# Query chunks and dense blocks of a hybrid attention kernel taken from the last to the first

### What does this kernel compute?

```python
def reference(x, c, ...):
    h = rmsnorm(x, g_norm) * (1.0 + scale) + shift
    q, k, v, f_logit, z_a, u, z_b, g_a, g_b = split(h @ w_in)
    log_f = log_sigmoid(f_logit + b_f)
    y_a = forgetting_attention(q, k, v, log_f) * silu(z_a)   # causal, 8 heads of 64, F = cumsum(log_f)
    y_b = gelu(s5_ssm(u, ...))                               # complex diagonal state space
    y_b = y_b * sigmoid(y_b @ w_glu + b_glu) * silu(z_b)
    merged = sigmoid(g_a) * (y_a @ w_up_a) + sigmoid(g_b) * (y_b @ w_up_b)
    return rmsnorm(x + gate * (merged @ w_out), g_final)

def forgetting_attention(q, k, v, log_f):
    for i in range(S // 128):
        s = q_i . k[:end_i] * scale + F[q_i] - F[:end_i]     # masked to s <= t
        out_i = softmax(s) @ v[:end_i]
```

### Which lines change?

The chunk at place o of the order is now g = 7 - o, in the tiles, in the loads of queries and keys, and in the dense blocks, which read the matching rows of the normalised input, of x and of the state-space output and write the matching rows of the result. The tuple's first element in the plan, which buffers, stores and transposes count by, is the place o and no longer g. The late weights stay as they were, one load per second state-space group. Nothing else of the plan is edited.

```diff
 def attn_tiles():
     tiles = []
-    for g in range(NCH):
+    for o in range(NCH):
+        g = NCH - 1 - o
         for h in range(8):
             for kt in range(8 * g):
-                tiles.append((g, h, [(kt, 0, 4, 0, False)]))
+                tiles.append((o, h, [(kt, 0, 4, 0, False)]))
             P, O = 8 * g, 8 * g + 4
...
-        chunks = [(g, h, c) for g in range(NCH) for h in range(8) for c in range(g + 1)]
+        chunks = [(g, h, c) for g in range(NCH) for h in range(8) for c in range(NCH - g)]
         chunk_at = {key: i for i, key in enumerate(chunks)}
-        chunk_last = [first[g * 8 + h] + 8 * c + 7 if c < g else last[g * 8 + h] for g, h, c in chunks]
+        chunk_last = [first[g * 8 + h] + 8 * c + 7 if c < NCH - 1 - g else last[g * 8 + h] for g, h, c in chunks]
...
-                    sp.dma_start(out=Qb[u % 3][:], in_=K.Q_d[h, :, g * 512:(g + 1) * 512]).then_inc(s_q[u % 3], 16)
+                    sp.dma_start(out=Qb[u % 3][:], in_=K.Q_d[h, :, (NCH - 1 - g) * 512:(NCH - g) * 512]).then_inc(s_q[u % 3], 16)
...
-                if h == 5 and c == g and g >= 1:
+                if h == 5 and c == NCH - 1 - g and g >= 1:
                     sp.wait_ge(s_dve, dn["T", g - 1, 1])
                     sp.dma_start(out=K.yaT_d[g - 1], in_=yaS[:]).then_inc(s_yst, 16)
...
-                    pool.dma_start(out=hTb[0][:], in_=K.hT_d[0]).then_inc(s_h[0], 16)
+                    pool.dma_start(out=hTb[0][:], in_=K.hT_d[NCH - 1]).then_inc(s_h[0], 16)
...
-                r0 = (2 * b + 1) * 512 + t * 128
+                r0 = (2 * (NCH - 1 - b) + 1) * 512 + t * 128
...
-                    c = min((i_t - first[u]) // 8, g)
+                    c = min((i_t - first[u]) // 8, NCH - 1 - g)
```

More of the change, by code:

```diff
@@ L1095, in attn_tiles @@
     tiles = []
-    for g in range(NCH):
+    for o in range(NCH):
+        g = NCH - 1 - o
         for h in range(8):
             for kt in range(8 * g):
-                tiles.append((g, h, [(kt, 0, 4, 0, False)]))
+                tiles.append((o, h, [(kt, 0, 4, 0, False)]))
             P, O = 8 * g, 8 * g + 4
[L1101 to L1105, removed]
+            tiles.append((o, h, [(P, 0, 4, 0, False)]))
+            tiles.append((o, h, [(O, 0, 4, 0, True)]))
+            tiles.append((o, h, [(P + 1, 1, 3, 0, False), (P + 3, 3, 1, 384, False)]))
+            tiles.append((o, h, [(O + 1, 1, 3, 0, True), (O + 3, 3, 1, 384, True)]))
+            tiles.append((o, h, [(P + 2, 2, 2, 0, False), (O + 2, 2, 2, 256, True)]))
     return tiles
@@ L1402, in yb_in @@
                 for fc in range(4):
-                    pool.dma_start(out=ybP[:, fc], in_=K.y_d[:, fc * 128:(fc + 1) * 128, b * 64:(b + 1) * 64].rearrange("j p n -> p j n")
+                    pool.dma_start(out=ybP[:, fc], in_=K.y_d[:, fc * 128:(fc + 1) * 128, (NCH - 1 - b) * 64:(NCH - b) * 64].rearrange("j p n -> p j n")
                                    ).then_inc(s_yb, 16)
@@ L1427, in pool_prog @@
                         pool.wait_ge(s_dve, dn["fin", b - 1] - 3 + t)
-                        n = 4 * (b - 1) + t
+                        n = 4 * (NCH - b) + t
                         pool.dma_start(out=K.out[n * 128:(n + 1) * 128, :], in_=xj[t][:]).then_inc(s_out[t], 16)
@@ L1432, in pool_prog @@
                         pool.wait_ge(s_pf, pf["gb", b - 1, 7])
-                    pool.dma_start(out=hTb[(b + 1) % 2][:], in_=K.hT_d[b + 1]).then_inc(s_h[(b + 1) % 2], 16)
+                    pool.dma_start(out=hTb[(b + 1) % 2][:], in_=K.hT_d[NCH - 2 - b]).then_inc(s_h[(b + 1) % 2], 16)
                     pool.wait_ge(s_dve, dn["nat", b])
@@ L1445, in pool_prog @@
                 pool.wait_ge(s_dve, dn["fin", b] - 3 + t)
-                n = 4 * b + t
+                n = 4 * (NCH - 1 - b) + t
                 pool.dma_start(out=K.out[n * 128:(n + 1) * 128, :], in_=xj[t][:]).then_inc(s_out[t], 16)
```

### What does the profiler show before the change?

The page is one execution under the profiler, slowest core; times in us unless marked ns, Lnnn a source line. Parts: engine busy times, 40 slices in busy tenths (PEclk is TensorE's granted clock), DMA queues, the critical chain, the costliest instruction groups (busy, mean ns, idle before and its releaser), DMA issues.

```text
span 2275.9 us, 50489 instructions; the slowest of 8 cores (2251.7 to 2275.9 us)
## 1 busy us (share of the span) xinstructions
PE 2012.0 (88%) x17458; PEld 1090.9 (48%) x17458; DVE 1068.0 (47%) x1927; ACT 1503.7 (66%) x1938; POOL 319.6 (14%) x367
## 2 busy tenths in 40 slices
PE   5589976988768888988979999989999999999997
PEld 1354533443335555555545555555555544444443
DVE  4476766677644565655621111221111256655664
ACT  2354443546537899999979999999999933323332
POOL 1132213223110122222120000010000011101100
PEclk9799988989887999999989999999999999999999
DMA  9646567454474778876552222253222233123320
GB/s 258 147 138 196 165 168 225 156 173 132 137 209 140 179 197 191 199 182 188 152 151 76 88 74 77 73 149 110 76 74 85 62 121 112 50 63 111 111 75 37
DMA packets 171795, 301.92 MB, mean 133 GB/s; under 512 B 24232, under 2 KB 106568, under 8 KB 168328
## 3 DMA queue, kind: packets, MB, share of 16 engines
q1 hardware_dynamic: 126752, 169.48, 25.8%
q0 software_dynamic: 43936, 127.06, 20.7%
q10 hardware_dynamic: 864, 2.15, 0.3%
HBM read 227.12 MB, written 85.20 MB: 137 GB/s over the span
## 4 chain that ended last, share of the span: by engine, by line
PE 51%; ACT 7%; DMA 5%; issue 4%; DVE 3%; SPq 0%; POOL 0%; DVEq 0%; ACTq 0%; POOLq 0%
PE a_S L1468 19%; PE a_O L1491 9%; ACT a_pT L1656 5%; PE z_pf L1591 5%; DMA a_V<-V_d 4%; PE a_S L1591 4%; PE z_pf L1577 2%; PE a_O L1591 2%; PE a_S L1577 2%; PE a_S L1562 2%; PE z_pf L1562 2%; PE a_O L1577 1%; PE a_O L1562 1%; DVE z_x L1788 1%; PE z_pf L1521 1%
## 5 line engine op out<-in xcount | busy, mean ns | idle before, releaser
L1656 ACT ACTIVATE a_pT<-a_S 128x1024 bf16<-128x1024 f32 x1056 | 1028.6, 1024 | 85.0 <-PE a_O L1491 26.3
L1468 PE MATMUL a_S<-a_Q,a_K 70*128 70x512 bf16 (+3 forms) x2304 | 650.0, 367 | 98.7 <-ACT a_pT L1656 52.9
L1491 PEld LDWEIGHTS a_O<-a_V,a_pT 128*128 128x128 bf16 x8448 | 399.6, 98 | 219.5 <-issue 14.5
L1491 PE MATMUL a_O<-a_V,a_pT 128*128 128x65 bf16 x8448 | 437.2, 195 | 0.4 <-ACT a_pT L1656 0.4
L1468 PEld LDWEIGHTS a_S<-a_Q,a_K 70*128 70x128 bf16 x2304 | 173.6, 98 | 281.0 <-issue 221.3
L1765 DVE SCALAR_TENSOR_TENSOR z_t<-z_th,z_pf 128x512 f32<-128x512 bf16 x56 | 38.5, 687 | 265.5 <-PE z_pf L1577 261.4
L1429 POOL DMA_DIRECT2D out<-z_x x28 | 15.0, 536 | 956.9 <-DVE z_x L1788 956.0
L657 PE MATMUL p_pf<-p_hT,wu 128*128 128x512 bf16 x512 | 123.4, 399 | 14.2 <-DVE p_K L812 10.4
L486 POOL TENSOR_SCALAR p_hn<-p_x,p_rstd 128x1024 bf16<-128x1024 f32 x32 | 104.6, 3270 | 215.4 <-DVE p_rstd L829 215.4
L631 PE MATMUL p_pf<-wv,p_hT 128*128 128x512 bf16 x512 | 125.3, 389 | 1.3 <-DVE p_uT L812 1.3
L657 PE MATMUL p_pf<-p_hT,wk 128*128 128x512 bf16 x512 | 118.7, 385 | 0.0
(11 more groups left out here) (336 smaller groups left out, 3059.7 us busy)
## 6 DMA issues: line engine op xcount, KB each, us to landing
a_K<-K_d SPq DMA_DIRECT2D x288, 140.0 KB
a_V<-V_d SPq DMA_DIRECT2D x288, 130.0 KB
p_x<-x SPq DMA_DIRECT2D x60, 512.0 KB, 6.5
z_x<-x POOLq DMA_DIRECT2D x32, 512.0 KB, 12.1
out<-z_x POOLq DMA_DIRECT2D x32, 512.0 KB, 3.7
M_d<-s_M SPq DMA_DIRECT2D x32, 320.0 KB, 3.3
z_mg<-M_d POOLq DMA_DIRECT2D x32, 320.0 KB, 4.8
V_d<-p_V POOLq DMA_DIRECT2D x16, 520.0 KB, 6.2
```

The source lines that it names most:

```text
L1468: mm = pe.matmul(S[a % 2][:, c0:c0 + nq * 128], lhsT=k_t[:, k0:k0 + 128], rhs=q_t[:, i0 * 128:(i0 + nq) * 128], start=(j == 0), stop=(not ...
L1491: mm = pe.matmul(o3[:, i0 + t, :], lhsT=pT[a % 3][:, c0:c0 + 128], rhs=v_t[:, kt - 8 * c, :], start=new, stop=ends)
L1656: act.activation(out=pT[a % 3][:], in_=S[a % 2][:], func=AF.Exp).then_inc(s_exp, 1)
```

### How fast was the old version?

| what | value |
|---|---|
| time, three runs | 2283.08, 2286.3, 2411.47 us, median 2286.3 us |
| profiled execution: own time, span of its slowest core | 2277.9 us, 2275.9 us |
| busy: PE, ACT, DVE, POOL | 2012.0, 1503.7, 1068.0, 319.6 us |
| exponentials, L1656 | 1056 of 1024 ns, 1028.6 us |
| device-memory traffic | 301.92 MB, mean 133 GB/s |
| chain that ended last | PE 51%, ACT 7%, DMA 5% |

### What did the forecast say?

The prediction took ScalarE's 1056 exponentials to set attention's pace, TensorE close behind and pacing the dense blocks after it. It summed 2286 - 10 (start) + 7 (end) = 2283 us, 8 times in 10 between 2266 and 2305 us.

### What happened to the run time?

Faster: a run takes 1.0% less time than it did.

| | before | after |
|---|---|---|
| time, median | 2284.69 us | 2260.8 us |
| ratio of the times | | 0.9899, 95% interval 0.9874 to 0.9923 |
| profiled execution: own time, span of its slowest core | 2277.9, 2275.9 us | 2260.7, 2259.7 us |

The change made the kernel 1% faster, by 23.9 us between the medians.

The account below looks back on a forecast made before the run.

Parts of the forecast that it names:

- The permutation takes no work away, late stretch and tail keep their length.: Attention's late stretch and the dense tail: same 1056 pair-slots, loads and dense matmuls, so both keep their length.
- About 10 us come back from the short heads at the start.: Start of attention: with 30.5 slots per head there instead of 2.5 and 6.5, about 10 us come back.
- About 7 us are returned at the end: End of attention: 72 short slots meet dense work on a full TensorE, VectorE's head work queued; 7 us of gain returned.
- The stall of the first dense block stays as long: First dense block: tile store issued near slot 389, block there near 400; waits of 14.0 and 12.1 us stay about as long.
- Nothing else moves.: Rest of the kernel: only the short heads' place moves; no gain or loss was put on other slots.
- the sum 2286 - 10 + 7: Whole kernel: 2286 us, less 10 us at the start, plus 7 us at the end, gives 2283 us.
- The rival named in the prediction: First dense block's stall doubles and short heads at the end stall TensorE 10 us more: about 2308 us; no own chance.

### Why was the prediction wrong?

The main cause of the gain: before, the short heads of chunks 0 and 1 opened the second stage, where their loads were asked for too few slots ahead of a busy DMA system. TensorE stood waiting, and its granted clock was at its lower level for part of the time after. The first 72 slots, which these two chunks filled before, took 94.9 us before and 80.4 us after. With two more key and value buffers and one more query buffer, and no chunk moved, they took 84.2 us and the kernel 0.9926 (0.9900 to 0.9952) of the time before.

Point by point, in stretches of slots counted from the first exponential (1056 slots, medians of the cores):

- *The permutation takes no work away, late stretch and tail keep their length.* Nearly right: 50 exponentials per 50 us late for 51, slots 440 to 1036 2.5 us longer, 456.2 us after the last one for 455.8.
- *About 10 us come back from the short heads at the start.* Right in mechanism, too small: 14.5 us. The price was read from the rows of waits (9.7 us), but a wait costs more than itself. TensorE's mean granted clock from 690 to 740 us was 0.81 before and 0.89 after, its two levels being 1.2 and 2.4 GHz. After the wait that ends at 758.51 us the granted clock fell from 1.00 to 0.50, and the pair of score matmuls at 760.76 us took 1.06 us, against 0.59 at the full clock. The Trainium skill, page "TensorE: Matmul & The Clock Gate", section "HAM oscillation — how this bites in real kernels", describes a kernel in which waits for transfers stand between short pieces of matmul work, and says that after such a wait TensorE goes on at the lower clock; these rows agree.
- *About 7 us are returned at the end, because the short heads meet dense work on a full TensorE and VectorE's head work stands behind dense work.* Right in size (7.5 us, 19.6 to 27.1 us from slot 1036 on), but not shown in mechanism: the rows there show TensorE waiting 4.7 us for loads, and with the deeper buffers in the reversed kernel the stretch took 24.3 us. The 7 us had no row behind them, so the match is in part luck.
- *The stall of the first dense block stays as long, because the attention tile's store is issued shortly before the block.* Wrong: slots 420 to 440 went from 33.7 to 28.1 us. VectorE's wait for the tile did stay (14.0 to 16.5 us), but not because of the store: GpSimd's queue issues the tile's load behind the last state-space output in both kernels. And TensorE's wait is set by what follows in its own order. Two output banks serve the dense work; before, chunk 4 ended at slot 420 and its transposes took the second one; after the reversal no chunk ends near there. With only those transposes moved back by 16 slots the wait of TensorE fell from 12.1 to 8.2 us.
- *Nothing else moves.* Wrong by 5.0 us in slots 72 to 350. More buffers in the old order take away every wait on a load there and still leave 289.5 us, against 283.2 with the same buffers in the reversed order. Of these 6.3 us, 3.9 stand where chunks 2 and 3 end in the old order (slots 154 to 176 took 24.1 us for 21.5, slots 264 to 308 45.8 for 44.5, much alike on all cores). The rows below suggest why; the remainder stays open.

TensorE's waits on loads and on VectorE from 775 to 1075 us, a stretch inside slots 72 to 350, before (the last row is its wait for an output bank ahead of a chunk's transposes):

```profile
PE a_S L1468 <- DMA a_V<-V_d: 7.9, 9, 3.1
PE z_pf L1521 <- DVE z_x L1713: 2.4, 3, 0.8
PE z_pf L1551 <- DVE z_x L1692: 1.9, 2, 1.0
```

And after, where the stretch has one chunk end, at slot 244, and no wait ahead of its transposes:

```profile
PE a_S L1470 <- DMA a_V<-V_d: 2.3, 5, 1.1
PE z_pf L1523 <- DVE z_x L1715: 0.8, 1, 0.8
```

No run moved the transposes of chunks 2 and 3, so this part of the cause is read from the trace and not shown by an experiment.

The step that failed is therefore the sum 2286 - 10 + 7. Its first term, priced by the waits alone, was 14.5 instead of 10, and two gains that were put at nothing measured 5.6 us (the first dense block) and 5.0 us (slots 72 to 350). With these, and 7.5 and 2.5 us lost late, the sum is about 2271 us. Most of the 10 us that still part it from 2260.8 us lie in its base: 2286 us is 8.1 us over the profiled execution of the kernel before (2277.9 us), in which the terms were read. Between the two profiled executions the time fell by 17.2 us, and the slots account for 15.4 of them; what sets the kernel before apart from run to run was not traced.

The rival named in the prediction came about in neither half: the stall of the first dense block did not double but became shorter, and the short heads at the end cost 7.5 us, which the forecast had already, and not 10 us more.

### What carries over to other kernels?

Count a prefetch in the time that the buffered work lasts, not in buffers: by the code the same four key and value buffers ask 7.5 slots ahead where a head has 2.5 slots and 12 slots ahead where it has 30.5, and a slot lasts about 1 us. Then ask what else uses the DMA engines in that time: in slots 770 to 792, with long heads, 12 slots were too few as well, beside a burst of GpSimd's loads. When a new order of work makes a kernel faster, try what a deeper prefetch does in the old order (here three quarters of the gain at the start), and where an engine stalls behind another one's wait, ask which instruction comes next in its own order: moving that one shortened a stall from 12.1 to 8.2 us. The Trainium skill, page "DMA: Bandwidth & Descriptors", section "Rules for kernel authors", advises issuing a transfer early and waiting for it late; the run with more buffers agrees (94.9 to 84.2 us).

### What did the runs show that was not expected?

- One load of 1,024 KB beside a store of 512 KB and the state-space loads held the DMA share at 0.93 to 1.03 for some 10 us, and loads of 140 and 130 KB that were issued 1 us behind it were used only 10 us after their issue.
- More buffers also shortened slots 440 to 1036, from 626.3 to 621.9 us in the old order and from 628.8 to 624.7 us in the reversed one, although the heads there are long. Nearly all of it stands in slots 770 to 792 in both orders (27.8 to 23.7 us and 27.7 to 23.2 us), where GpSimd's queue loads inputs of the next dense blocks in one burst.
- A queue that issues loads and stores in one order makes a store's wait into a wait of the loads: in the reversed kernel with more buffers the store waits 2.2 us at the end, and behind it TensorE waits 2.1 us for a load.
